# Applying the router's shift: on whole row tiles by POOL, instead of per block and per column by DVE and TensorE

### What does this kernel compute?

```python
hp = modulate(rms_norm(xp, norm_ffn[l]), mp[3], mp[4])     # context tokens
hs = modulate(rms_norm(xs, norm_ffn[l]), ms[3], ms[4])     # latent tokens
xp = xp + mp[5] * hier_moe(hp, *moe)
xs = xs + ms[5] * hier_moe(hs, *moe)
# modulate(h, shift, scale) = h * (1 + scale) + shift
# hier_moe: logits of 4 groups and 32 experts = h @ w + b; the best group,
# in it the two best experts; (silu(h @ up_a) * (h @ up_b)) @ down for each,
# summed with the softmax weights
```

### What does the change do?

The shift is no longer added by the extra product and per block. It is added to the token rows before they are stored:

- POOL adds, at the start of its `moe(l)`, the shift row of its kind to each of the five tiles of `htok` (128 x 1024), each as soon as both halves are evicted (`htok_a`). SP stores a tile when `h_tok` says that it is done.
- SP broadcasts both shift rows (512 KB each) to all partitions, in place of `delta_row` (512 KB) and `shift_x` (4 KB).
- `take_rows` becomes a plain copy.
- The context tile is turned like the others, `cdiag`, `delta` and the two extra columns of xA are gone.
- The constant rows of the logits come from a new function `router_bias`: 16 products of 36 columns, whose weights are a shift column broadcast to 128. It runs in the head units (layer 0, bank 7) and ahead of the layer norm's spread product (layer 1, bank 3). DVE adds `rb` (`router_shift`), and in the head units TensorE waits for that (`coef`) before the transposes of the second unit, since they reuse the bank.

```diff
                             sp.wait_ge(ev("ln_d"), 4 * KD)
-                        sp.wait_ge(ev("coef"), DELTA[l])
-                        for c, src in enumerate((modT[:, l, 24:24 + KD, 0], delta[:, l, :])):
-                            sp.dma_start(shift_rows[2 * l + c].rearrange("(k p) -> p k", p=P), src,
-                                         allow_slow_non_contiguous=True).then_inc(ev("shift_dma"), 16)
+                        sp.wait_ge(ev("mod_c"), MODC + 5)
+                        for c in range(2):
+                            sp.dma_start(shift_rows[2 * l + c].rearrange("(k p) -> p k", p=P), modT[:, l, 24:24 + KD, c],
+                                         allow_slow_non_contiguous=True) \
+                                .then_inc(ev("shift_dma"), 16)
                     if e == 2:
                         sp.wait_ge(ev("shift_dma"), 64 * l + 32)
-                        sp.dma_start(shift_x[:, :].rearrange("p (h m) -> p h m", h=2),
-                                     shift_rows[2 * l].rearrange("(h p m) -> p h m", h=2, m=4)).then_inc(ev("shift_dma"), 16)
-                        sp.dma_start(delta_row, shift_rows[2 * l + 1].partition_broadcast(P)).then_inc(ev("shift_dma"), 16)
+                        for c in range(2):
+                            sp.dma_start(shift[c], shift_rows[2 * l + c].partition_broadcast(P)).then_inc(ev("shift_dma"), 16)
                     if e == NPLACE - 2:
                         for t in range(NT):
-                            sp.wait_ge(ev("htok_a"), 2 * NT * l + 2 * (t + 1))
+                            sp.wait_ge(ev("h_tok"), NT * l + t + 1)
                             sp.dma_start(h_rows[2 * t * P:2 * (t + 1) * P, :].rearrange("(p h) n -> p (h n)", h=2),
...
                 last.then_inc(ev("mod_mm"), 1)
+            def router_bias(l, b):
+                for c in range(2):
+                    for k in range(KD):
+                        last = pe.matmul(PS[:, b, ROUTE * c:ROUTE * (c + 1)], bc(modT[:, l, 24 + k, c:c + 1], [P, P]), wr[:, k, :],
+                                         start=(k == 0), stop=(k == KD - 1))
+                last.then_inc(ev("shift_mm"), 1)
             def raw_logits(l, m):
...
                         i = (k % 2) * BLK
-                        last = pe.matmul(PS[i:i + c, 2 * n, 0:SEG + 2 * n], wr_flat[:, ROUTE * k:ROUTE * k + c],
-                                         xA[:, k, n * SEG:SEG + n * (SEG + 2)], start=(m == 0), stop=(m == KD // 2 - 1))
+                        last = pe.matmul(PS[i:i + c, 2 * n, 0:SEG], wr_flat[:, ROUTE * k:ROUTE * k + c],
+                                         xA[:, k, n * SEG:(n + 1) * SEG], start=(m == 0), stop=(m == KD // 2 - 1))
                     if m == KD // 2 - 1:
...
                         pe.wait_ge(ev("norm_a"), 2 * NT)
+                        pe.wait_ge(ev("wr_in"), 32)
+                        pe.wait_ge(ev("mod_c"), MODC + 5)
+                        router_bias(0, 7)
                     else:
                         pe.wait_ge(ev("lat_c"), len(LATENT))
-                        pe.wait_ge(ev("mod_c"), MODC + 5)
+                        pe.wait_ge(ev("coef"), BIASED[0])
                     raw = qkraw[:, (u - 2) % 3, :].rearrange("p (h n) -> p h n", h=HEADS)
...
                                          cst[0:PAIR, C_SEL:C_SEL + ROUTE], start=True, stop=True)
-                    for c in range(2):
-                        last = pe.matmul(PS[:, 6, (NT + c) * ROUTE:(NT + c + 1) * ROUTE], bc(rs[0:PAIR, T + c:T + c + 1], [PAIR, P]),
-                                         cst[0:PAIR, C_SEL:C_SEL + ROUTE], start=True, stop=True)
                     last.then_inc(ev("routing"), 1)
...
                         pe.wait_ge(ev("gating"), GATING * l + 1)
-                    b = (1, 3, 7, 0)[i % 4]
                     for j in range(4):
-                        rows = xA[:, 4 * half + j, cols(t)]
-                        if t < ST:
-                            last = pe.transpose(quad(b)[:, j, :], rows, ident)
-                        else:
-                            pe.matmul(quad(b)[:, j, :], rows, ident, start=(j == 0), stop=False)
-                    if t == ST:
-                        pe.wait_ge(ev("shift_dma"), 64 * (l + 1))
-                        pe.wait_ge(ev("cdiag"), l + 1)
-                        last = pe.matmul(PS[:, b, :], cdiag, delta_row[:, 512 * half:512 * half + 512], start=False, stop=True)
+                        last = pe.transpose(quad((1, 3, 7, 0)[i % 4])[:, j, :], xA[:, 4 * half + j, cols(t)], ident)
                     last.then_inc(ev("htok_t"), 1)
...
                 modulation(5 * KD + 4 + m)
+            pe.wait_ge(ev("wr_in"), 64)
+            router_bias(1, 3)
             pe.wait_ge(ev("diag"), DIAG["ln"] + 1)
...
                         .then_inc(ev("squared"), 1)
-                    if k == 0:
-                        act.activation(xA[:, :, T:TW], modT[:, l, 24:24 + KD, :], ACT.Copy)
                     act.activation(xA[:, k, 0:SAMPLE], xT[:, k, 0:SAMPLE], ACT.Copy, scale=modA[:, q, k, 0:1])
...
                 act.activation(ss[:, 1, 0:NT], PS[:, 4, 0:NT], ACT.Sqrt, bias=eps, scale=1.0 / D).then_inc(ev("root"), 1)
-                act.wait_ge(ev("root"), ROOT[q])
-                act.activation(cdiag, ident, ACT.Copy, scale=ss[:, 1, ST:ST + 1]).then_inc(ev("cdiag"), 1)
             def norm_tiles():
...
                    ALU.mult).then_inc(ev("diag"), 1)
-            def shift_delta(l):
-
-                tt(delta[:, l, :], modT[:, l, 24:24 + KD, 1], modT[:, l, 24:24 + KD, 0], ALU.subtract).then_inc(ev("coef"), 1)
+            def router_shift(l, b):
+                dve.wait_ge(ev("shift_mm"), l + 1)
+                tt(lbias[:, :, :], PS[:, b, 0:2 * ROUTE].rearrange("p (c n) -> p c n", c=2),
+                   bc(rb[:, l, :].unsqueeze(1), [P, 2, ROUTE]), ALU.add).then_inc(ev("coef"), 1)
             dve.memset(cnt_flat[:, EXPERTS:EXPERTS + 1], 0.0)
...
                     if u == 2:
+                        dve.wait_ge(ev("late_in"), 16 * 13)
+                        router_shift(0, 7)
                         dve.wait_ge(ev("h_c"), 3)
...
             dve.wait_ge(ev("mod_c"), MODC + 5)
-            shift_delta(0)
             coef(1)
...
                     dve.wait_ge(ev("routing"), ROUTING * l + n + 1)
-                    dve.tensor_copy(rs[0:PAIR, n * SEG:SEG + n * (SEG + 2)], PS[0:PAIR, 2 * n, 0:SEG + 2 * n]) \
-                        .then_inc(ev("gating"), 1)
+                    dve.tensor_copy(rs[0:PAIR, n * SEG:(n + 1) * SEG], PS[0:PAIR, 2 * n, 0:SEG]).then_inc(ev("gating"), 1)
                 dve.wait_ge(ev("coef"), RSTD[l])
                 dve.wait_ge(ev("routing"), ROUTING * l + 3)
-                if l == 0:
-                    dve.wait_ge(ev("late_in"), 16 * 13)
-                tt(lbias, PS[:, 6, NT * ROUTE:(NT + 2) * ROUTE].rearrange("p (c n) -> p c n", c=2),
-                   bc(rb[:, l, :].unsqueeze(1), [P, 2, ROUTE]), ALU.add)
                 link(tt(lgt[:, :, :], PS[:, 6, 0:NT * ROUTE].rearrange("p (t n) -> p t n", t=NT),
...
                     dve.wait_ge(ev(f"rows_t{l}"), n + 1)
-                    tt(xblk.rearrange("p (c m) n -> p m c n", c=2), quad(3).rearrange("p m (c n) -> p m c n", c=2),
-                       bc(shift_x[:, :].rearrange("p (c m) -> p m c", c=2).unsqueeze(3), [P, 4, 2, BLK]), ALU.add) \
-                        .then_inc(ev(f"xblk_c{l}"), 1)
+                    dve.tensor_copy(xblk.rearrange("p (c m) n -> p m c n", c=2),
+                                    quad(3).rearrange("p m (c n) -> p m c n", c=2)).then_inc(ev(f"xblk_c{l}"), 1)
                 def gate_block(n):
...
                             .then_inc(ev("wdiag"), 1)
-                dve.wait_ge(ev("shift_dma"), 64 * (l + 1))
                 take_landed(0)
...
                     coef(3)
-                    shift_delta(1)
+                    router_shift(1, 3)
             add_out(1)
...
                     pool.wait_ge(ev("side_out"), 64)
+                pool.wait_ge(ev("shift_dma"), 64 * (l + 1))
+                for t in range(NT):
+                    pool.wait_ge(ev("htok_a"), 2 * NT * l + 2 * (t + 1))
+                    pool.tensor_tensor(htok[:, t, :], htok[:, t, :], shift[0 if t < ST else 1], ALU.add) \
+                        .then_inc(ev("h_tok"), 1)
                 def settle(i):
```

21 lines of the change are left out of this document (8 added, 13 removed).

### Where does the old version spend its time?

One profiled execution on the slowest core, in us unless ns is written; L12 is line 12 of the kernel. 1 busy time (PEld: TensorE's weight loads), 2 busy tenths in 40 slices (PEclk: granted clock), 3 DMA queues, 4 the chain that ended last, 5 costly groups with the idle time before them and its releaser, 6 DMA issues.

```text
span 1372.6 us, 21148 instructions
## 1 busy us (share of the span) xinstructions
PE 1227.7 (89%) x7007; PEld 789.8 (58%) x7008; DVE 530.4 (39%) x1256; ACT 382.3 (28%) x783; POOL 392.7 (29%) x731
## 2 busy tenths in 40 slices
PE   6999998989999679998784899999999499999977
PEld 5666777555567545554443766666577355555437
DVE  3120423776612522221111439999313422222214
ACT  2220036656511311111110346664413111111110
POOL 0300100300000033443333138996100234444430
PEclk9999999979999889999997799999799699999998
DMA  9775654010036679999984901111753799999955
GB/s 377 257 282 204 257 211 162 3 62 1 1 38 223 262 263 421 423 423 423 423 355 173 281 31 62 62 62 32 189 194 122 267 362 412 368 422 423 423 247 230
DMA packets 104934, 323.73 MB, mean 236 GB/s; under 512 B 20917, under 2 KB 54683, under 8 KB 82339
## 3 DMA queue, kind: packets, MB, share of 16 engines
q1 hardware_dynamic: 84272, 289.32, 55.0%
q0 software_dynamic: 12464, 21.91, 4.5%
q10 hardware_dynamic: 8131, 11.59, 2.4%
HBM read 313.48 MB, written 27.10 MB: 248 GB/s over the span
## 4 chain that ended last, share of the span: by engine, by line
PE 65%; SPq 9%; DMA 9%; issue 5%; DVE 5%; ACT 3%; POOL 3%; ACTq 0%; POOLq 0%; DVEq 0%
PE PS L684 10%; PE PS L1049 10%; PE PS L1176 10%; PE PS L730 8%; PE PS L1071 5%; SPq L553 4%; DMA arena<-in_moe_w_up 4%; SPq L556 3%; PE PS L1117 3%; PE PS L645 3%; PE PS L913 3%; DMA ring<-in_ada_w 2%; PE PS L1034 2%; DMA ring<-in_moe_w_up 2%; PE PS L926 1%
## 5 line engine op out<-in xcount | busy, mean ns | idle before, releaser
L1653 DVE TENSOR_TENSOR arena<-arena,PS 128x128 f32<-128x128 f32 (+3 forms) x109 | 40.3, 387 | 295.7 <-ACT arena L1548 192.1
L730 PE MATMUL PS<-ring,arena 128*128 128x256 f32 (+1 forms) x640 | 143.5, 378 | 1.7 <-ACT arena L1360 1.7
L1176 PE MATMUL PS<-arena,ring 128*128 128x320 f32 x512 | 141.7, 438 | 3.5 <-issue 2.2
L1049 PE MATMUL PS<-ring,arena 128*64 128x256 f32 x1088 | 131.3, 393 | 14.6 <-DMA ring<-in_moe_w_up 12.3
L1049 PE MATMUL PS<-arena 128*64 128x256 f32 x1120 | 130.7, 383 | 15.3 <-DMA arena<-in_moe_w_up 14.2
L684 PE MATMUL PS<-arena,ring 128*128 128x320 f32 x512 | 140.0, 436 | 4.8 <-DVE arena L1938 3.7
L2431 POOL TENSOR_TENSOR arena<-arena 128x655 f32<-128x655 f32 x91 | 130.0, 1428 | 46.5 <-ACT arena L1619 33.4
L730 PEld LDWEIGHTS PS<-ring,arena 128*128 128x128 f32 x640 | 116.9, 194 | 29.0 <-issue 14.5
L1176 PEld LDWEIGHTS PS<-arena,ring 128*128 128x128 f32 x512 | 97.8, 192 | 47.3 <-issue 8.6
L684 PEld LDWEIGHTS PS<-arena,ring 128*128 128x128 f32 x512 | 98.0, 192 | 46.4 <-issue 6.8
L2197 DVE SCALAR_TENSOR_TENSOR PS<-arena,vecT,PS 128x655 f32<-128x655 f32 x124 | 112.2, 905 | 4.2
(11 more groups left out here) (347 smaller groups left out, 1579.4 us busy)
## 6 DMA issues: line engine op xcount, KB each, us to landing
ring<-in_moe_w_up SPq DMA_DIRECT2D x64, 1024.0 KB
arena<-in_moe_w_up SPq DMA_DIRECT2D x64, 1024.0 KB
ring<-in_ada_w SPq DMA_DIRECT2D x48, 1024.0 KB
ring<-in_moe_w_down SPq DMA_DIRECT2D x32, 1024.0 KB
arena<-in_moe_w_down SPq DMA_DIRECT2D x32, 1024.0 KB
arena<-y_rows ACTq DMA_DIRECT2D x10, 1024.0 KB
ring<-in_od_w_in SPq DMA_DIRECT2D x16, 512.0 KB
ring<-in_ev_w_in SPq DMA_DIRECT2D x7, 1024.0 KB
```

Source lines behind the costliest of these rows:

```text
L730: last = pe.matmul(z_bank(i)[:, 0:n], hT[:, k, t * P:t * P + P], w[:, k, 0:n], start=(k == 0), stop=(k == KD - 1))
L1049: last = pe.matmul(PS[i * BLK:(i + 1) * BLK, 0, 0:2 * P].rearrange("p (a n) -> p a n", a=2), xblk[:, k, :], w[:, k % 4, :, i * P:(i + 1) * P],
L1176: last = pe.matmul(PS[:, 2 * a + n, 0:SEG], w[:, k, a, :], hT[:, k, n * SEG:(n + 1) * SEG], start=(k == 0), stop=(k == KD - 1))
```

### How long did it take before?

| | us |
|---|---|
| median of 3 runs | 1374.55 |
| profiled execution, its own time | 1374.55 |
| its span | 1372.6 |

### What was predicted before the run?

Expert stages were taken as bound by weights or TensorE, starting after a serial routing chain to the first gather. Products 3 + 7.3 plus routings 2 x 7.4 gave 25.1 us on 1374.55, so 1399.5; range 1394 to 1406.

### Faster or slower?

Slower: a run takes 1.6% more time than it did.

The changed kernel takes 1394.74 us (median of 4 runs, 1394.18 to 1398.1), the kernel before beside it 1374.19 (4 runs, 1372.01 to 1375.23): a ratio of 1.0156, 95% interval 1.0136 to 1.0177, so 18.7 to 24.3 us slower. The forecast was 1399.5 with its own range from 1394 to 1406. The profiled execution took 1396.16, its span is 1394.3, 21.7 more than before. Lines from the page of the changed kernel: busy time, the granted clock in 40 slices, and the chain that ended last.

A forecast was written before the change was run, and what follows sets the result against it.

The forecast's parts named there:

- What bounds the stages: Expert stages: limited by weights or TensorE's successive blocks; a delay of the first block goes on to the end one for one.
- What leaves: Routing: removed products end ACT's evictions 2 us sooner, 2 us per layer if unobstructed; take_rows copy and second broadcast cost nothing.
- Products, layer 0: +3: Head units: router-bias products take 4.1 us, 1.3 covered; +3 taken, bounds 0 and 6 (if the clock falls).
- Products, layer 1: +7.3: Ahead of the layer norm's spread product: router-bias products uncovered at 1.2 GHz, +7.3 us, lower bound 4.1.
- The adds: 7.4 per layer: Routing: five POOL adds of 2.3 us hold DVE's two-operand instructions; counts 8.9 later, first block +7.4 us per layer.
- so I take 4: First gather's latency from end of issue: 5.45 us now, 2.0 without weights in flight; 4 taken as weights just run out.
- The rule on the shared port: Routing: two-SBUF-input DVE instructions and SBUF-reading POOL ones exclude each other for the whole instruction, so long adds block too.
- No hold: Rival, routing: POOL's long adds don't hold DVE; each layer gains 2 us, only products cost, +6.3, 1381; chance 0.17.
- the shorter chain: Rival: only TensorE's removed products and the exponential's wait are on the path; -2 us per layer, 1370.5; chance 0.05.
- The stores as last wait: Rival, routing: gather waits for POOL's adds, not the routing; +1 to +3 us per layer, about 1389; chance 0.03.
- Partial hold: Rival, routing: DVE gets half of 18 instructions done during adds; +3 to +5 us per layer, 1391 total; chance 0.12.

The follow-up runs named there:

- the edited kernel before: Kernel before with DVE's wait for the exponential and the sum moved behind the expert counts, the reciprocal behind the block lists: 1368.54 us against 1374.22, ratio 0.9959.

### Why the prediction held, and where its sizes were off

- **What bounds the stages.** A delay of the first block goes on one for one: 11.2 at the first block of layer 0, 11.4 at the last. Right there; in layer 1 1.2 more is added in the blocks (20.2, then 21.5).
- **What leaves.** ScalarE's evictions ended 2.1 sooner relative to the logits (7.7 against 9.8) and gained nothing while the adds hold DVE, as forecast; that DVE's wait for the exponential is worth some 1.5 per layer when nothing replaces it, the edited kernel before shows. The copy in `take_rows` and the second broadcast left no trace in the blocks of layer 0 (236.6 against 236.4). Layer 1's take 240.7 against 239.4, but 240.2 in the kernel with the router-bias products alone, which has neither.
- **Products, layer 0: +3.** Sized at 4.1 less 1.3 of cover. They took 3.76 at 2.4 GHz, and the stage ended 2.2 later: right in its mechanism, 0.8 too high. In the profiled execution the clock fell, which the prediction had as its upper bound of 6 with a small chance for the total: it cost 5.5 there, and it happened in three of the seven profiles that have the products.
- **Products, layer 1: +7.3.** The spread product begins 6.9 after the first of them (986.20 to 993.05) and the stage ends 6.7 later; no cover, clock at 1.2 GHz throughout. Right.
- **The adds: 7.4 per layer.** This is the mis-sized term: 5.5 and 5.2. The chain up to the gather came out as worked: first add at 458.8 on the time base of before (464.55 - 5.7), adds of 2.36 against 2.3, their end at 470.5 against 471.1, six of the chain's two-operand instructions done by then against five, the join at 475.0 against 475.9, the counts 7.9 later against 8.9. What failed is "so I take 4" for the gather's latency: from the end of its issue to the landing it was 2.75 (5.45 before), in layer 1 3.29 (6.27 before). The weight loads, 10 us later themselves, ended 1.8 us after the end of the issue; in the kernels with held loads, with none in flight, the latency is 1.8. The forecast took 1.45 off the latency and the runs took off 2.7 and 3.0, so this step makes 1.3 of the 1.9 missed in layer 0 and 1.5 of the 2.2 in layer 1. The rest is the gather's issue, 8.3 later relative to the logits and not 8.9.
- **The rule on the shared port.** In the kernel before, a DVE instruction with two SBUF operands was held to the end of a POOL copy of 0.40 us; in the changed kernel such instructions are held to the ends of the long adds. The Trainium skill, SBUF — State Buffer, section "Who interferes with whom", says it of every GpSimd instruction that reads SBUF. The multiply with a constant, which reads and writes 1024 columns in SBUF for 2.77 us, held DVE's two-operand instructions for about its first microsecond and let them run after that. There the measurement decides against the Trainium skill; for the adds of this change the two agree.
- **The rivals.** No hold (1381) and the shorter chain (1370.5) are excluded by the held instructions and by the total, whose interval begins at 1374.2 + 18.7 = 1392.9. The stores as last wait (1389) are excluded by the timeline: they have landed when SP issues its first weight load at 478.82, 14.0 ahead of the gather, and in the 12.1 us between join and gather POOL waits on DVE. Partial hold isn't excluded by the total. The prediction's 1391, 1387 to 1394 doesn't follow from the rival's own +3 to +5 per layer: with the products' 10.3 these give 1391 to 1395, so the measured 1394.74 lies inside, and the runs' 5.5 and 5.2 per layer just above the rival's 5. What speaks against it is the count. It needs nine of the 18 instructions done under the adds and a join 2 to 3 us sooner than forecast; six were done, and the join came 0.9 sooner.

The forecast's sum was 25.1, the runs' difference 20.5: layer 0's products 2.2 to 5.5 instead of 3, layer 1's 6.9 instead of 7.3, the routings 10.7 instead of 14.8. These terms add to 19.8 with the clock at 2.4 GHz in the head units. So the waits on the path were the ones forecast, but the latency of the gather was mis-sized and the sum was 4.6 too high; that the median still lies inside the range 1394 to 1406, by 0.7, is partly luck, and the interval reaches below it.

### What carries over to other kernels?

Work that is given to GpSimd because GpSimd is idle is not free if VectorE runs a chain of short two-operand instructions at that time: look at whether the long instruction has two SBUF operands (the adds held the chain to their ends, the multiply for its first microsecond), and count how many links of the chain stand under it. An element-wise add that TensorE or an eviction did on the way is cheap where it is; before moving it, find the wait that ends last in that stage (here the exponential and the first gather's latency, worth 10 us together without moving any arithmetic). A gather whose data a stage waits for should be issued when no bulk load is in flight: let the bulk loads stop ahead of it and go on behind it.

### What did the runs show of the hardware that was not expected?

- GpSimd's multiply of 128x1024 with a constant takes 2.77 us (10 of 10 within 2.76 to 2.79), more than its add of two such tiles, 2.36 (2.33 to 2.41), and an add with a broadcast column takes 1.9. The multiply holds VectorE's two-operand instructions only at its start (those of 36 and 40 columns end 1.1 us after it begins, those of 320 columns 1.4; 10 of 10), the adds to their ends. A cast of ten columns beside the multiply's end took 0.86 instead of 0.17, twice.
- The first data packet (4 KB) of an indirect gather comes 0.71 to 0.73 us after the end of its issue when no weight load is running or the last one ends within 1.0 us (six cases in three kernels), 3.1 to 3.3 when loads go on for over 4 us (12 cases), and 1.0 to 1.4 when they end after 1.5 to 1.9 us (six cases). These are read from the DMA packets of the traces.
- Programs that are the same up to this place had a granted clock of 2.4 GHz in one and of 1.2 GHz in another: behind the new products of layer 0 it fell in two of five such profiles, and in one of the two kernels with the products alone. It is worth 1.6 to 3.3 us.
- The 32 records of the router-bias group take 3.76 us at 2.4 GHz and 7.04 at 1.2.
